# Where forty modulation blocks stand in the order of a fused two-part transformer kernel

## The chip, the cores and the metric

The kernel runs on one core of one Trainium2 chip, as one program written engine by engine: TensorE (matmuls), VectorE, ScalarE, GpSimd (called POOL in the profile) and SyncE (SP), which issues most of the loads. The engines are tied together by semaphores written by hand. The metric is the device time of one execution in microseconds. Times of stretches and instructions come from one profiled execution.

## The reference, cut to what matters

The reference is a diffusion-style block of two layers followed by a second stack of two layers, all in fp32, on 256 latent tokens (and 256 context tokens in the first part), width 1024. Only the first part matters here. Each of its layers takes six modulation vectors per token kind from one matrix product with the conditioning vector:

```python
for i in range(DEPTH):                       # DEPTH = 2
    mod_l = jnp.split((jax.nn.silu(c) @ w_mod[i] + b_mod[i])[:, None, :], N_MOD, axis=-1)
    mod_c = jnp.split((jax.nn.silu(c_ctx) @ w_mod[i] + b_mod[i])[None, None, :], N_MOD, axis=-1)
    h_l = modulate(rms_norm(x, norm1_g[i]), mod_l[0], mod_l[1])     # h * (1 + scale) + shift
    h_c = modulate(rms_norm(ctx, norm1_g[i]), mod_c[0], mod_c[1])
    y_l, y_c = mixer_i(h_l, h_c, ...)        # i = 0: differential attention, i = 1: neighbourhood attention
    x = x + mod_l[2] * y_l
    x = x + mod_l[5] * squared_relu_mlp(modulate(rms_norm(x, norm2_g[i]), mod_l[3], mod_l[4]), w_mlp1[i], w_mlp2[i])
    if i < DEPTH - 1:                        # the same for ctx, with mod_c
        ...
```

`w_mod[i]` is 1024 x 6144. The second part (feed-forward, a hybrid mixer, cross attention, feed-forward, twice) is not touched but for the place of some constants.

## The kernel before, in words

**Weights.** All weights pass through a ring of three slots of 8 KB a partition (`RING = 3`). The list `blocks` gives their order, and almost every block is 1 MB. SyncE goes through the list in order (lines 2792 to 2813); ahead of the load of block i it waits until block i-3 has been read. There are two kinds of blocks. A *split* block is turned into two parts for exact fp32 products: ScalarE writes the rounded high part `Wh` (`prepare`, line 1523), VectorE subtracts to get the low part `Wl` (line 2044), and the ring slot is free once both halves are done. There are two buffers of `Wh` and `Wl`. `prepare((0,))` does the first half of a block, `prepare((1,))` the second. ScalarE's `prepare` waits for the block's load and for the buffer of two blocks before. A *raw* block, which is what the modulation uses, is read by TensorE straight from the ring (`modulation_block`, line 956: 8 matmuls of 128x32 by 128x256, four at a time beside each other in the array), and its slot is free once TensorE has read it.

**Modulation.** `w_mod` of both layers makes 48 blocks of 256 columns. Eight are needed ahead of the first norm and come another way. The other 40 go through the ring. Their products gather in one PSUM bank, `mod_sum`, which is also the fourth bank of the pool A, so that pool is three banks wide as long as the modulation runs (`A.width = BANKS - 1`). They gather in groups (`MOD_GROUPS`); at a group's end ScalarE copies the bank (`copy_group`), TensorE turns it (`fold_group`), ScalarE copies again (`copy_folded`), and VectorE adds the bias (`add_group`).

**Where the 40 stand.** Twenty stand in the projections of the first layer: TensorE makes 16 tiles of queries and keys and then four value halves, and behind each of the first 20 steps one modulation block is read (`next_modulation(j)`, at the end of the loop body in `first_layer`). The other twenty stand in the first attention (`modulated`, five in eight steps). So all are read by about 318 us.

**A norm.** `norm` on TensorE sums the squares (line 767), from squares made by ScalarE (line 1534) and partly added by GpSimd. ScalarE takes logarithm and exponential for the reciprocal root (line 1581 and 1583; line 1557 and 1560 for the first norm of the second layer), VectorE adds a Newton step, and then eight tiles follow one by one: scaled by VectorE (line 2135), shifted and rounded by ScalarE (line 1567), the low half by VectorE (line 2142). The next projection takes the tiles as they come (line 802, `side_by_side`). While the residual is added ahead of a norm, ScalarE converts weights ahead of their use; the last call in that stretch does half a block, and the norm does the other half behind its root:

```python
                if (n + 1) * per == KT:
                    for k in range(n * per, KT):
                        square(k, tcols, (key, k))
                    prepare(last)                  # last = (0,)
```

The three norms that the change speaks of are ("n2", 0), ("n1", 1) and ("n2", 1): those ahead of the first feed-forward, of the second layer's projections and of the second feed-forward.

Of the kernel before, what the change touches and what calls it, by code (L numbers as in the profile page):

```python
# [45 lines left out]
QK_MOD = 20  # L46
# [52 lines left out]
def constant_pack():  # L99
# [10 lines left out]
    put("ones", np.ones((P, S)))  # L110
# [17 lines left out]
    put("minus", -np.ones((P, P)))  # L128
# [11 lines left out]
    qc, kc = p % GRID_W, t % GRID_W  # L140
    start = np.clip(qc - NA_COLS // 2, 0, GRID_W - NA_COLS)
    inside = (kc[None, :] >= start[:, None]) & (kc[None, :] < start[:, None] + NA_COLS)
    back = p // GRID_W * GRID_W + GRID_W - 1 - qc
    put("ncol", np.where(inside, 0.0, NEG)[back])
    half = HEAD // 2
    freq = np.power(np.float32(10000.0), -np.arange(half, dtype=np.float32) * np.float32(2.0 / HEAD)).astype(np.float32)
    put("freq", freq[p % half][:, None])
# [6 lines left out]
LATE_CONST = CONST["minus"][0]  # L154
# [132 lines left out]
def modulation_step(i):  # L287


    places = (0, 1, 3, 5, 6)  # L290
    n = QK_MOD + i // 8 * 5 + (places.index(i % 8) if i % 8 in places else -99)
    return n if QK_MOD <= n < LATER_MOD else None
# [21 lines left out]
def program(nc, I, out):  # L314
    ctx = ExitStack()
    with ctx:
# [91 lines left out]
        modtwo = big(12288, 2, 256)  # L408
        cT = big(12800, KT, 64)
        fold = BIG[:, 13312:13344]  # L410
        modt = big(13344, 2, 64)
# [84 lines left out]
        const_late = sem("const_late")  # L496
        mod_in = [sem(f"mod_in{k}") for k in range(KT)]
# [87 lines left out]

        def first_weights(i):
            w = I["a_w_qkv" if i == 0 else "b_w_qkv"][0]
            if i == 0:
                later = [columns_of_modulation(m) for m in range(LATER_MOD)]
                columns(w, 0, 256)  # L590
                for n in range(12):
# [13 lines left out]
            by_columns(I["a_w_o" if i == 0 else "b_w_o"][0], 0, D)  # L605
            if i == 1:
                late_bias.append(len(blocks))
            n = CHUNK * P
            for c in range(FF1 // n + 1):
                if c < FF1 // n:  # L610
# [56 lines left out]
        late_bias = []  # L667
# [94 lines left out]
        def _(pe):  # L762
# [342 lines left out]
            def near_attention(tag):  # L1105

                for s in range(len(NEAR_STEPS) + 3):
# [17 lines left out]
                    if s >= 3:  # L1125
# [5 lines left out]
                        for k in range(4):  # L1131
                            for m in range(2):
# [3 lines left out]
                                   v_full if k == 3 and m else None)  # L1136

            def first_layer(i):
                if i == 0:
                    modulation(0)  # L1140
                else:
                    norm(("n1", i), ALL)
                tiles = qk_tiles(i)
                order = len(tiles)
                for j in range(order + 2):
# [30 lines left out]
                    if i == 0:  # L1176
                        next_modulation(j)
                for n in range(2, 4):
                    values_half(value_tiles(i, 1), CTX_TOKS + LAT_TOKS, 512, n - 2)
                    if i == 0:  # L1180
                        next_modulation(order + n)
# [1659 lines left out]
```

## Time and profile before

| | us |
|---|---|
| median of 3 timed runs | 2639.97 (2639.59 to 2641.43) |
| profiled execution, its own time | 2636.35 |
| its span, first to last instruction | 2634.6 |
| TensorE busy in the span | 2504.4 |
| VectorE busy | 1702.7 |
| ScalarE busy | 1234.4 |
| GpSimd busy | 234.2 |

The mean granted clock of TensorE in the span is 0.984 of the full one. Loads move 148 GB/s on the mean. In the first 334 us, where the modulation blocks are read, the slices of the page show up to 274 GB/s. The second part, from about 1170 us on, is not changed.

### The profile page before, as it was taken

What the parts mean: (1) busy time and instruction counts of PE and PEld (TensorE: products, weight loads), DVE (VectorE), ACT (ScalarE), POOL (GpSimd) and SP (SyncE); (2) the same over time, 40 slices, a digit from 0 to 9 for tenths busy, and PEclk for the clock granted to TensorE, in tenths of its full rate; (3) what the DMA queues carried; (4) which work ended last, traced back from release to release, by engine and by line L of the source; (5) the groups of instructions that cost most, each with busy time, mean ns of one, the idle gap of its engine ahead of it and who ended that gap; (6) DMA issues with size and microseconds to landing.
All of it is one profiled execution on the core that took longest, in us unless ns stands there. A gap on an engine that the chain in (4) does not pass through costs nothing.

```text
span 2634.6 us, 41665 instructions
## 1 busy us (share of the span) xinstructions
PE 2504.4 (95%) x16871; PEld 2220.0 (84%) x16871; DVE 1702.7 (65%) x3153; ACT 1234.4 (47%) x2228; POOL 234.2 (9%) x277
## 2 busy tenths in 40 slices
PE   6999989999989999999999999999999999999998
PEld 4666578888877689999989979899899899798997
DVE  4664855545575666677657677776766576777764
ACT  3434733322255554554444455544544444555443
POOL 1000110000053310000010012000000100120001
PEclk9999999999989999999999999999999999999999
DMA  7656623232234335556564525465765644254654
GB/s 274 216 166 201 225 67 110 96 96 96 96 102 106 81 115 164 169 163 177 168 173 147 155 76 175 127 192 163 205 180 166 171 148 153 80 175 127 189 166 122
DMA packets 497135, 393.74 MB, mean 149 GB/s; under 512 B 26168, under 2 KB 464704, under 8 KB 496048
## 3 DMA queue, kind: packets, MB, share of 16 engines
q1 hardware_dynamic: 494144, 384.92, 48.3%
q0 software_dynamic: 2080, 3.53, 1.1%
q8 instruction: 134, 2.20, 0.4%
q10 hardware_dynamic: 720, 2.62, 0.3%
q14 instruction: 57, 0.47, 0.1%
HBM read 389.99 MB, written 1.05 MB: 148 GB/s over the span
## 4 chain that ended last, share of the span: by engine, by line
PE 85%; DVE 9%; ACT 3%; issue 1%; DMA 1%; POOL 1%; SPq 0%; DVEq 0%; ACTq 0%
PE pv L802 35%; PE pa L802 31%; PE pv L1266 6%; PE pv L767 4%; PE pv L1265 3%; DVE Wl L2044 3%; PE pa L767 2%; PE pa L772 1%; ACT Wh L1523 1%; DMA ring<-in_a_w_qkv_dram 1%; PE pa L956 1%; DVE HTl L2051 0%; POOL BIG L2764 0%; DVE TMP L2135 0%; DVE HTl L2029 0%
## 5 line engine op out<-in xcount | busy, mean ns | idle before, releaser
L2044 DVE TENSOR_TENSOR Wl<-ring,Wh 128x1024 fp32r<-128x1024 f32 (+4 forms) x688 | 757.9, 1142 | 268.9 <-ACT Wh L1523 265.3
L1523 ACT ACTIVATE Wh<-ring 128x1024 fp32r<-128x1024 f32 (+4 forms) x688 | 641.1, 980 | 495.1 <-PE pv L802 329.2
L802 PE MATMUL pa<-HTl,Wh 128*128 128x256 f32 (+1 forms) x1648 | 539.4, 327 | 37.6 <-DVE HTl L2142 23.6
L802 PE MATMUL pv<-HTl,Wh 128*128 128x256 f32 (+1 forms) x1872 | 539.0, 288 | 16.1 <-DVE T L2478 5.9
L802 PE MATMUL pv<-HTh,Wh 128*128 128x256 f32 (+1 forms) x1872 | 537.2, 287 | 0.0
L802 PE MATMUL pv<-HTh,Wl 128*128 128x256 f32 (+1 forms) x1872 | 537.2, 287 | 0.0
L802 PE MATMUL pa<-HTh,Wl 128*128 128x256 f32 (+1 forms) x1648 | 521.4, 316 | 0.0
L802 PE MATMUL pa<-HTh,Wh 128*128 128x256 f32 (+1 forms) x1648 | 521.1, 316 | 0.0
L802 PEld LDWEIGHTS pa<-HTl,Wh 128*128 128x128 f32 x1648 | 320.2, 194 | 71.5 <-issue 44.5
L802 PEld LDWEIGHTS pv<-HTl,Wh 128*128 128x128 f32 x1872 | 359.6, 192 | 21.8 <-issue 11.9
L802 PEld LDWEIGHTS pv<-HTh,Wh 128*128 128x128 f32 x1872 | 359.6, 192 | 2.6
L802 PEld LDWEIGHTS pv<-HTh,Wl 128*128 128x128 f32 x1872 | 359.7, 192 | 2.4
L802 PEld LDWEIGHTS pa<-HTh,Wl 128*128 128x128 f32 x1648 | 320.3, 194 | 20.2 <-issue 1.4
L802 PEld LDWEIGHTS pa<-HTh,Wh 128*128 128x128 f32 x1648 | 319.9, 194 | 18.3
L1266 PE MATMUL pv<-HID,Wh 128*128 128x512 f32 x704 | 246.9, 398 | 0.0
L2703 POOL TENSOR_TENSOR Pb<-Pb 128x256 f32<-128x256 f32 (+1 forms) x60 | 62.6, 1043 | 1453.0 <-ACT Pb L1534 1452.0
L1265 PE MATMUL pv<-HID,Wl 128*128 128x256 f32 x672 | 188.9, 281 | 0.0
L802 PE MATMUL pv<-HID1l,Wh 128*128 128x512 f32 (+1 forms) x512 | 172.0, 336 | 0.0
L802 PE MATMUL pv<-HID1h,Wl 128*128 128x512 f32 (+1 forms) x512 | 172.0, 336 | 0.0
L802 PE MATMUL pv<-HID1h,Wh 128*128 128x512 f32 (+1 forms) x512 | 172.0, 336 | 0.0
L2172 DVE SCALAR_TENSOR_TENSOR XT<-pv,MOD,XT 128x256 f32<-128x256 f32 x216 | 95.7, 479 | 112.0 <-PE pv L802 111.2
L1266 PEld LDWEIGHTS pv<-HID,Wh 128*128 128x128 f32 x704 | 130.5, 188 | 30.0
(277 smaller groups left out, 3308.7 us busy)
## 6 DMA issues: line engine op xcount, KB each, us to landing
ring<-in_ffn_w_gu_dram SPq DMA_DIRECT2D x176, 512.0 KB, 5.1
ring<-in_w_mlp_dram SPq DMA_DIRECT2D x64, 1024.0 KB, 5.3
ring<-in_ffn_w_down_dram SPq DMA_DIRECT2D x64, 704.0 KB, 4.6
ring<-in_w_in_dram SPq DMA_DIRECT2D x42, 1024.0 KB, 5.2
ring<-in_w_mod_dram SPq DMA_DIRECT2D x40, 1024.0 KB, 5.6
ring<-in_a_w_qkv_dram SPq DMA_DIRECT2D x12, 1024.0 KB, 5.3
ring<-in_b_w_qkv_dram SPq DMA_DIRECT2D x12, 1024.0 KB, 5.2
ring<-in_w_out_dram SPq DMA_DIRECT2D x8, 1024.0 KB, 5.0
```

The source lines that it names most:

```text
L767: m = nc.tensor.matmul(o, lhsT=lhsT, rhs=rhs, start=start, stop=stop)
L772: m = nc.tensor.transpose(o, x, C("ident"))
L802: m = nc.tensor.matmul(o, lhsT=x, rhs=y, start=first and j == 0, stop=last and j == 2)
L956: m = nc.tensor.matmul(mod_sum[32 * j:32 * j + 32, 0:256], lhsT=cT[:, k, 30 - 2 * at:62 - 2 * at], rhs=w[:, k, :], start=at == 0 and k < 4 ...
L1265: nc.tensor.matmul(b[:, 0:S], lhsT=wl[:, k, :], rhs=HID2h[:, kk, :], start=False, stop=False)
L1266: m = nc.tensor.matmul(b.rearrange("p (a n) -> p a n", a=2), lhsT=wh[:, k, :], rhs=HID2[:, :, kk, :], start=kk == 0, stop=kk == 2 * half - 1)
L1523: ins = nc.scalar.activation(Wh[rows, p % SPLIT, a:b], ring[rows, i % RING, a:b], ACT.Copy)
L2044: ins = v.tensor_tensor(Wl[rows, p % SPLIT, a:b], ring[rows, i % RING, a:b], Wh[rows, p % SPLIT, a:b].bitcast(F32), ALU.subtract)
L2172: m = v.scalar_tensor_tensor(XT[:, k, half], b[:, at:at + S], MOD[:, i, gate * KT + k, w:w + 1], XT[:, k, half], ALU.mult, ALU.add)
L2703: nc.gpsimd.tensor_tensor(a, a, squares(k)[:, 0:N], ALU.add).then_inc(sum_ready, 1)
```

## The change

Nine modulation blocks stay with the projections (`QK_PLACES`), 21 stand in the first attention, three behind each of the norms ("n2", 0), ("n1", 1) and ("n2", 1), and the fortieth behind the first linear of the second feed-forward. In the ring, the three stand between the first and the second block of the weights that follow the norm. In the projections a block is read ahead of the rotation's matmul and no longer behind it. There are five groups in place of four; the fourth is copied, folded and added in the second layer's attention, the fifth in the second feed-forward. So `mod_sum` is needed until then, and pool A stays three banks wide. The last value tile of the second layer goes through pool V and is copied by VectorE, as in the first layer. The buffers of the modulation move to the place of the constants that only the second part needs, which are loaded in the second feed-forward (`const_last`). The order of `prepare` calls ahead of the norms is not changed.

```diff
-QK_MOD = 20
+QK_PLACES = (0, 2, 4, 6, 8, 10, 12, 15, 17)
+QK_MOD = len(QK_PLACES)
+DIFF_MOD = 21
+HOLE_MOD = 3
...
-MOD_GROUPS = ((0, FIRST_MOD), (FIRST_MOD, 16), (FIRST_MOD + 16, 16), (FIRST_MOD + 32, 8))
-MOD_COPIED = {18: 2, 32: 3}
-MOD_FOLDED = {0: 1, 18: 2, 34: 3}
-MOD_ADDED = {2: 1, 23: 2, 36: 3}
+AFTER_DIFF = QK_MOD + DIFF_MOD
+AFTER_MLP = AFTER_DIFF + HOLE_MOD
+LAST_MOD = AFTER_MLP + HOLE_MOD
+MOD_GROUPS = ((0, FIRST_MOD), (FIRST_MOD, 16), (FIRST_MOD + 16, 8), (FIRST_MOD + 24, 12), (FIRST_MOD + 36, 4))
+MOD_COPIED = {10: 1, 23: 2}
+MOD_FOLDED = {10: 1, 23: 2}
+MOD_ADDED = {15: 1, 28: 2}
+NEAR_COPIED, NEAR_FOLDED, NEAR_ADDED = 2, 4, 6
...
+        def modulation_columns(m0, m1):
+            for m in range(m0, m1):
+                src, c = columns_of_modulation(m)
+                columns(src, c, 256, False)
...
-                    for src, c in later[2 * n:2 * n + 2] if n < 8 else later[8 + n:9 + n]:
-                        columns(src, c, 256, False)
-                for src, c in later[QK_MOD:]:
-                    columns(src, c, 256, False)
+                    for at, place in enumerate(QK_PLACES):
+                        if n == (place // 2 if place < 16 else place - 8):
+                            modulation_columns(at, at + 1)
+                modulation_columns(QK_MOD, AFTER_DIFF)
+                by_columns(I["a_w_o"][0], 0, D)
             else:
-                by_columns(w, 0, 2 * D)
+                by_columns(w, 0, 256)
+                modulation_columns(AFTER_MLP, LAST_MOD)
+                by_columns(w, 256, 2 * D)
...
+                elif c == 0:
+                    by_columns(I["w_mlp1"][i], 0, 256)
+                    first = LAST_MOD if i else AFTER_DIFF
+                    modulation_columns(first, first + HOLE_MOD)
+                    by_columns(I["w_mlp1"][i], 256, n)
+                    if i:
+                        modulation_columns(LAST_MOD + HOLE_MOD, LATER_MOD)
...
-            return [(V if i == 0 and t == 3 else A, ("v", i, c, t)) for t in range(4)]
+            return [(V if t == 3 else A, ("v", i, c, t)) for t in range(4)]
...
                     norm(("n1", i), ALL)
+                    for n in range(AFTER_MLP, LAST_MOD):
+                        next_modulation(n)
...
+                    if i == 0 and j in QK_PLACES:
+                        next_modulation(QK_PLACES.index(j))
                     if j >= 2 and i == 0:
                         pe.wait_ge(qn_ready, seen.more(qn_ready))
                         group(V, ("qr", i, j - 2), lambda b: b[:, 0:S], [(C("pairs"), tiles[j - 2][0][:, LAT], None)])
...
-                    if i == 0:
-                        next_modulation(j)
...
                 if i == 0:
-                    pe.wait_ge(mod_copied, len(MOD_GROUPS))
-                    A.width = BANKS
+                    A.width = BANKS - 1
                 norm(("n2", i), tc)
+                first = LAST_MOD if i else AFTER_DIFF
+                for n in range(first, first + HOLE_MOD):
+                    next_modulation(n)
...
+                            if i and (c, j) == (0, 0):
+                                for n in range(LAST_MOD + HOLE_MOD, LATER_MOD):
+                                    next_modulation(n)
+                        if i and c == 1:
+                            fold_group(4)
+                            A.width = BANKS
...
-                for _ in range(4 if i else 1):
-                    prepare()
+                if i:
+                    for _ in range(3):
+                        prepare()
+                    copy_in(value_tiles(i, 0)[3][1], Va[:, 3, 0:512], lambda b: b[:, 0:512])
+                prepare()
+                copy_in(value_tiles(i, 1)[3][1], Va[:, 3, 512:D], lambda b: b[:, 0:512])
...
+                if i in last_consts:
+                    sp.wait_ge(mod_added, len(MOD_GROUPS))
+                    sp.dma_start(con[:, LAST_CONST:CONST_W], I["pack"][:, LAST_CONST:CONST_W]).then_inc(const_last, 16)
```

## Rows read from the trace of the kernel before

**Rows 1.** The page, the chain that ended last: shares of the span by engine
```profile
PE 85%; DVE 9%; ACT 3%; issue 1%; DMA 1%; POOL 1%; SPq 0%; DVEq 0%; ACTq 0%
```
**Rows 2.** Waits of TensorE: engine, line waited for: us in total, times, longest
```profile
PE pa L802 <- DVE HTl L2142: 23.6, 4, 6.8
```
**Rows 3.** Timeline, first hole: start us, us, engine, line, operation [idle before <-releaser]
```profile
372.83 1.13 PE L767 MATMUL pa<-Lb,con 128*128 128x512 f32 x2 [0.77 <-ACT Lb L1534]
380.44 0.77 PE L802 MATMUL pa<-HTl,Wh 128*128 128x512 f32 x1 [6.48 <-DVE HTl L2142]
...
385.70 0.45 PE L802 MATMUL pa<-HTl,Wh 128*128 128x512 f32 x1
...
372.69 1.04 ACT L1523 ACTIVATE Wh<-ring 128x1024 fp32r<-128x1024 f32 x1
374.00 0.69 ACT L1581 ACTIVATE RS<-pa,con 128x512 f32<-128x512 f32 x1 [0.27 <-PE pa L767]
...
392.97 0.37 SPq L2803 DMA_DIRECT2D ring<-in_w_mlp_dram  x1
```
**Rows 4.** Release of a slot and the next load; landing times (330 to 700 us; page)
```profile
308.54 1.07 PE L956 MATMUL pa<-ring,BIG 128*32 128x256 f32 x16
309.67 0.37 SPq L2803 DMA_DIRECT2D ring<-in_a_w_o_dram  x1
DMA to landing us min/median/max: 4.9/5.1/6.2
ring<-in_w_mod_dram SPq DMA_DIRECT2D x40, 1024.0 KB, 5.6
```
**Rows 5.** Timeline, second hole, TensorE and ScalarE
```profile
733.13 1.04 PE L767 MATMUL pa<-Lb,con 128*128 128x512 f32 x2
740.07 0.55 PE L802 MATMUL pa<-HTl,Wh 128*128 128x256 f32 x1 [5.90 <-DVE HTl L2142]
...
732.89 1.04 ACT L1523 ACTIVATE Wh<-ring 128x1024 fp32r<-128x1024 f32 x1
734.20 0.69 ACT L1557 ACTIVATE RS<-pa,con 128x512 f32<-128x512 f32 x1 [0.27 <-PE pa L767]
```
**Rows 6.** Timeline, third hole, TensorE and ScalarE
```profile
958.78 0.70 PE L767 MATMUL pa<-Lb,con 128*128 128x256 f32 x2 [0.18 <-ACT Lb L1534]
963.92 0.55 PE L802 MATMUL pa<-HTl,Wh 128*128 128x256 f32 x1 [4.43 <-DVE HTl L2142]
...
958.64 1.04 ACT L1523 ACTIVATE Wh<-ring 128x1024 fp32r<-128x1024 f32 x1
959.58 0.46 ACT L1581 ACTIVATE RS<-pa,con 128x256 f32<-128x256 f32 x1
```
**Rows 7.** Projections: chain of waits (start, us, what), then the timeline
```profile
57.83 5.16 DMA ring<-in_a_w_qkv_dram
70.41 1.00 PE pa L956 x16
71.41 5.67 PE pa L802 x24
...
63.02 2.01 ACT L1523 ACTIVATE Wh<-ring 128x1024 fp32r<-128x1024 f32 x2 [4.29 <-DMA ring<-in_a_w_qkv_dram]
69.71 0.70 PE L767 MATMUL pv<-BIG,con 128*128 128x256 f32 x2 [2.82 <-DVE BIG L2345]
180.41 0.70 PE L767 MATMUL pv<-BIG,con 128*128 128x256 f32 x2 [4.42 <-DVE BIG L2345]
```
**Rows 8.** Timeline, end of the first attention
```profile
313.74 1.07 PE L956 MATMUL pa<-ring,BIG 128*32 128x256 f32 x16
317.27 1.05 ACT L1523 ACTIVATE Wh<-ring 128x1024 fp32r<-128x1024 f32 x1
326.06 0.52 PE L767 MATMUL pa<-BIG 128*128 128x16 f32 x4
```
**Rows 9.** Timeline of VectorE, start of the neighbourhood attention
```profile
878.48 0.42 DVE L2281 CUSTOM_DVE_ANT_0 Lb<-pv,con 128x256 f32<-128x256 f32 x1
```

More of the change, by code:

```diff
@@ L109, in constant_pack @@
     put("ident", np.eye(P))
-    put("ones", np.ones((P, S)))
+    put("ones", np.ones((P, P)))
     put("block", (p[:, None] // HEAD == p[None, :] // HEAD) * 1.0)
@@ L126, in constant_pack @@
     put("eps", np.full((P, 1), EPS))
-    put("minus", -np.ones((P, P)))
+    t = np.arange(S)
+    qc, kc = p % GRID_W, t % GRID_W
+    start = np.clip(qc - NA_COLS // 2, 0, GRID_W - NA_COLS)
+    inside = (kc[None, :] >= start[:, None]) & (kc[None, :] < start[:, None] + NA_COLS)
+    back = p // GRID_W * GRID_W + GRID_W - 1 - qc
+    put("ncol", np.where(inside, 0.0, NEG)[back])
+    half = HEAD // 2
+    freq = np.power(np.float32(10000.0), -np.arange(half, dtype=np.float32) * np.float32(2.0 / HEAD)).astype(np.float32)
+    put("freq", freq[p % half][:, None])
     pb = np.zeros((P, P))
@@ L139, in constant_pack @@
     put("ncausal", np.where(t[None, None, :] <= tok[:, :, None], 0.0, NEG).reshape(P, 2 * S))
[L140 to L147, printed above, removed]
     return np.concatenate(parts, 1).astype(np.float32)
@@ L153 @@
 PACK = np.concatenate([PACK, np.zeros((P, 512), np.float32)], 1)
-LATE_CONST = CONST["minus"][0]
+LATE_CONST = CONST["ncol"][0]
+LAST_CONST = CONST["halves"][0]
 class Pool:
@@ L407, in program, with spare @@
         posi = over("posi", [P, S], where["BIG"] + 4 * 12032, I32)
[L408 to L411, printed above, removed]
+        def spare(at, tiles, width):
+            return con[:, LAST_CONST + at:LAST_CONST + at + tiles * width].rearrange("p (t n) -> p t n", n=width)
+        modtwo = spare(0, 2, 256)
+        cT = spare(512, KT, 64)
+        modt = spare(1024, 2, 64)
+        fold = con[:, LAST_CONST + 1152:LAST_CONST + 1184]
         MODW = over("MODW", [P, 2048], where["SQ"])
@@ L588, in first_weights @@
             if i == 0:
-                later = [columns_of_modulation(m) for m in range(LATER_MOD)]
                 columns(w, 0, 256)
@@ L1136, in near_attention @@
                                    v_full if k == 3 and m else None)
+                    if s == NEAR_FOLDED:
+                        fold_group(3)
             def first_layer(i):
@@ L1175, in first_layer @@
                         values_half(value_tiles(i, 0), CTX_TOKS + LAT_TOKS, 512, 0)
-                    if i == 0:
-                        next_modulation(j)
                 for n in range(2, 4):
                     values_half(value_tiles(i, 1), CTX_TOKS + LAT_TOKS, 512, n - 2)
-                    if i == 0:
-                        next_modulation(order + n)
+                    if i == 0 and order + n in QK_PLACES:
+                        next_modulation(QK_PLACES.index(order + n))
                 if i == 0:
@@ L1774, in first_layer @@
                             rounded(HID1h[:, c % 2, j, 0:N], TMP[:, j % 2, 0:N])
+                        if i and c == 0:
+                            copy_group(4)
+                        if i and c == 1:
+                            copy_folded(4)
                     if c == FF1 // P // CHUNK and i == DEPTH - 1:
@@ L2323, in first_layer @@
                 else:
-                    gains(1, 0, 1)
+                    gains(1, 0)
                     v.tensor_copy(gq[:, 5:6], gq[:, 4:5]).then_inc(am_ready, 1)
@@ L2369, in first_layer @@
                     near_attention(("att", i))
+                    gains(1, 1)
                     N, tc = S, LAT
@@ L2387, in first_layer @@
                             rest(HID1h[:, c % 2, j, 0:N], HID1l[:, c % 2, j, 0:N], t)
+                        if i and c == 1:
+                            add_group(4)
                     if c == FF1 // P // CHUNK and i == DEPTH - 1:
```

26 lines of the change are left out of this document (15 added, 11 removed).

## The prediction

> **What bounds the kernel now.** I read the page first: TensorE holds 85% of the chain that ended last, so the end moves by what it executes in line and by what makes it stand [rows 1]. The waits of TensorE say where it stands: the longest stand there is the one for the low half of the normalised activations, line 2142, 23.6 us in four times [rows 2]. One of the four is the first norm at the start. The other three are the "holes" behind the later norms, and the timeline gives each: TensorE sums the squares (line 767), then stands until the first matmul of the next projection. That is 6.5 us from 373.96 to 380.44 [rows 3], 5.9 us in front of 740.07 [rows 5], 4.4 us in front of 963.92 [rows 6]. The change puts three modulation blocks of 1 MB into each. So I read next what ScalarE does in the hole [rows 3], since the normalised tiles come through it, and then the weight queue [rows 4]. In every hole ScalarE converts the first half of a weight block (line 1523) directly ahead of the logarithm that starts the root (line 1581, or 1557 in the second hole).
>
> **What leaves the projections.** In the chain of waits a modulation block costs 1.00 us in line between two groups of the projection [rows 7]. Twenty stood there, nine stay. The eleven that go were behind tiles 1, 3, 5, 7, 9, 11, 13, 14, 16 and behind the last two value halves. The block behind tile 15 runs inside the 4.42 us stand in front of 180.41, and it stays, with that stand. At the start there is more: the third weight block was issued at 57.83, because two modulation blocks stood ahead of it in the ring and it waited for the second weight block to be split; ScalarE stood 4.29 us for it, and TensorE stood 2.82 us in front of 69.71 [rows 7]. With one modulation block ahead, its slot is that of the first weight block, split by 41.3, so ScalarE converts it some 4.3 us sooner. TensorE then starts tile 2 1.0 us sooner, and after its 5.67 us, the square sums (0.86) and one block (1.0) finds its data there: tile 3 starts near 67.6 in place of 71.41, 3.8 us gained with the first removed block in it. The other ten are 10 x 1.00. Sum: -13.8 us. Bounds: -10 (the stand comes back) to -15.
>
> **What the first attention gains and loses.** It takes 21 blocks where it had 20; one is 1.0 us of TensorE, but it falls into the thin tail of the attention, and one fold of 0.52 us leaves there [rows 8]; together +0.5, between 0 and +1. A new wait is more: the slot of the first output-projection block is that of the third block from the end. That was the block of step 27, read by 309.61, with the load issued at 309.67 [rows 4]. Now it is the block of step 29, read at 313.74 + 1.07 = 314.81. The load lands 5.1 us later, at 320.0, and ScalarE wants it at 317.27 [rows 8]. Behind that conversion on ScalarE stand the copy of the turned probabilities and the exponentials of the last unit, and TensorE waits for both. ScalarE stands 2.7 us; I take +2.2 on the path, between 0 and +3.5.
>
> **What the three holes cost.** The three blocks themselves (3 x 1.0 us) fit into stands of 4.4 to 6.5 us. What does not fit is what stands behind them in the ring. The order is now: first weight block, three modulation blocks, second weight block, and the ring has three slots. The second weight block takes the slot of the first modulation block, and that one is read only behind the square sums, since TensorE has it in its order behind the norm. SyncE issues no load until the slot is free. But this second weight block is the very one whose first half ScalarE converts ahead of the logarithm: ScalarE converts in the order of the ring, it converts the third and fourth block of the output projection beside the first two linears (as `square_block` has it), the first up block beside the third, and at the fourth comes half of the second up block, at 372.69. The queue agrees: the load that needs this block's slot, three places on, is not issued before 392.97, in the hole's end, when both halves are split [rows 3]. So the conversion, done ahead of the sums until now, becomes a link of the chain: square sums, one modulation block, load, half a conversion, logarithm.
> - Read of the first modulation block: 1.00 [rows 7].
> - Issue by SyncE: 0.06, from 309.61 to 309.67 [rows 4].
> - Load of 1 MB: 4.9 to 6.2, median 5.1 in the stretch of the feed-forward; 5.6 for the modulation blocks, which were often issued two at a time, as two others follow here [rows 4]. I take 5.2, near the weight blocks' own.
> - Half a conversion: 1.04 [rows 3].
> Sum 7.3 us. In the first hole the logarithm began 0.04 us behind the sums; in the second 0.03; in the third 0.1 behind the sums too, as the conversion itself ended there [rows 3, 5, 6]. So +7.3, +7.3 and +7.2. All that follows in the hole (root, first tile, low half) moves as a whole, and TensorE with it: 3 x 7.3 = +21.8 us. The block's three microseconds of work hide in the longer stand. Bounds: with loads of 4.9 and 6.2 it is 7.0 to 8.3 each, +21 to +25; a load slowed by the two behind it is a rival below.
> A page on this: the Trainium skill, "DMA: Bandwidth & Descriptors", section "Anatomy of one DMA", says that the engines that move data never wait on semaphores, and that the wait is done by the sequencer that issues. The issue 0.06 us behind the block's last matmul agrees. Its fit there, 2.0 us plus the bytes at 436 GB/s, made for the other kind of queue, would give an estimate of 4.4 us for a load and 2.4 us less over the three holes; the rows of this queue say 4.9 at the least.
>
> The clock: behind each hole TensorE begins at 1.2 GHz, with twelve 512-column matmuls from 380.44 to 385.70, 0.44 us each [rows 3], where 24 take 5.67 us, 0.24 each, at 2.4 GHz [rows 7]. The blocks come at the head of the hole and some 10 us of idleness follow, longer than the 6.5 us behind which it began slow, so I give nothing back here. If it stayed at 2.4 GHz, the twelve slow steps of the first hole would shrink by 12 x 0.2 = 2.4 us, less where VectorE's low halves come later.
>
> **Smaller parts.** The fourth block behind the third norm stands behind the first up-projection, in full sight: +1.0. A tenth group (one more fold, copy and addition) in the feed-forward: the fold is 0.52 us of TensorE [rows 8]; +0.3, between 0 and +1. The fold, copy and additions in the neighbourhood attention lie on engines with hardly a gap: +0.7, between 0 and +1.5. In the second layer VectorE now copies the last value tile, and in its order the split of a weight block stands ahead of that copy; TensorE's first scores wait for the copy. VectorE began on the scores at 878.48, when that split was done [rows 9]. ScalarE, without its own last copy, begins that conversion 0.5 us sooner, then come 0.6 for the copy and 0.6 to the first score: +0.8, between 0 and +3. One accumulator bank fewer in this stretch: a group of four tiles has its bank three tiles back, and ScalarE copies a tile within one tile's 2.7 us or more, so nothing, at most +2. The late constants (0.9 MB) move from 58 us into the second feed-forward, where the ring is loaded some ten microseconds ahead: nothing. The gains of the last norm move behind the attention, where VectorE is idle.
>
> **The sum.** -13.8 + 0.5 + 2.2 + 21.8 + 1.0 + 0.3 + 0.7 + 0.8 = +13.5 us. The profiled execution took 2636.35 us with a span of 2634.6, 1.75 around it; it becomes 2649.9. The median of the timed runs, 2639.97, is 3.6 above the profiled one, so I forecast 2653.5 us.
>
> **Rivals.**
> A. Faster. The loads are no link of the chain: if the second weight block were in the ring ahead of the norm, or ScalarE took the logarithm ahead of the conversion, the holes would cost nothing and swallow nine blocks. For it: the stands are longer than the blocks. Against it: the order on ScalarE in all three holes [rows 3, 5, 6] and a ring of three. It decides at one point, when the conversion starts against the square sums. Price: +13.5 - 21.8 = -8.3, 2631.7 us. Chance 0.09.
> B. Much slower. The load that ScalarE waits for shares the channels with the two issued 1.0 and 2.0 us behind it. For it: loads issued in pairs have a median 0.5 us longer than single ones. Against it: none in the feed-forward took over 6.2 us [rows 4]. If two more megabytes were moved beside it at its own rate, half a load's time more, 2.6 us, for each hole and as much for the output projection's first block, 4 x 2.6: +10, 2664 us; it decides from loads of 7 us and more. Chance 0.15.
> C. About no change. The chain in the holes holds, but less of it is seen: the stand in front of 180.41 goes (-4.4), and the stall in the first attention hides (-2.2), with the small terms at nothing (-2.8). +4, 2644 us. Chance 0.10.
> D. The forecast as summed, with its terms within their bounds: 0.66; its own range is 2648 to 2659.
>
> **The numbers.** A change of 0.2% (5.3 us) is about what a measurement of this kernel can tell from none; that is 2634.7 to 2645.3. D and B are slower, with a third of C: 0.66 + 0.15 + 0.03 = 0.84. Same: the rest of C, 0.07. Faster: A, 0.09. The range takes D whole, the upper part of C and the lower part of B, and leaves A out: 2643 to 2662.
>
> **What would show it.** In the changed trace: in each hole three blocks right behind the square sums; the load of the weight block issued within 0.1 us of the first block's end; ScalarE's conversion beginning 5 us later, released by the DMA; the logarithm behind that; a stand of TensorE of about 11 us in the first hole less three for the blocks. In the projections a period of two tiles of 14.9 in place of 15.9 us, and no stand near 69. On ScalarE near step 30 of the first attention a wait for the output-projection block. The forecast is wrong if the logarithm follows the square sums within 0.1 us in the holes.

## The result, and the profile after

The changed kernel takes 2660.91 us (median of 4 runs, 2659.22 to 2662.25), against 2639.78 (2639.39 to 2641.43) for the kernel before beside it: 1.0077 times as long, 95% interval 1.0065 to 1.0089. That is slower by 21.1 us, where 13.5 were forecast. Its profiled execution took 2661.44 us, 25.1 more than that of before. The result lies inside the stated range of 2643 to 2662, but 1.1 us under its top and above the 2648 to 2659 that the summed forecast had for itself.

The shares of the chain of the changed kernel, from its page, and then its waits of TensorE (engine, line waited for: us in total, times, longest):

```profile
PE 84%; DVE 8%; ACT 3%; DMA 2%; issue 2%; POOL 1%; SPq 0%; DVEq 0%; ACTq 0%; POOLq 0%
```

```profile
PE pa L832 <- DVE HTl L2190: 38.3, 4, 11.3
PE pv L797 <- POOL BIG L2820: 11.5, 10, 2.1
...
PE pv L797 <- DVE BIG L2395: 4.4, 1, 4.4
```

The share of the DMA is 2% where it was 1% [rows 1], and the stand for the low half has grown from 23.6 to 38.3 us [rows 2]; with the 9 us of blocks that now lie in it, that is 24 us more. Lines have moved by some 30 to 60: 802 is 832, 767 is 797, 956 is 986, 1523 is 1565, 2142 is 2190, 2764 is 2820.

The second hole, in the chain of waits of the changed kernel (start, us, what):

```profile
730.66 1.96 PE pa L797 x4
732.62 1.04 PE pa L986 x16
733.68 5.25 DMA ring<-in_b_w_qkv_dram
...
738.95 1.06 ACT Wh L1565
...
745.76 8.37 PE pa L832 x45
```

Square sums, one modulation block, load, half a conversion: the chain runs through them in this order. Next, the load in the chain of the third hole, and the fourth block in sight behind the first linear:

```profile
967.69 5.66 DMA ring<-in_w_mlp_dram
...
987.00 1.00 PE pa L986 x16
```

The first hole in the timeline of the changed kernel, as in [rows 3]: TensorE resumes 15.20 us behind the start of the last sums, where it was 7.61, and ScalarE stood for the load.

```profile
364.18 1.12 PE L797 MATMUL pa<-Lb,con 128*128 128x512 f32 x2 [0.77 <-ACT Lb L1576]
379.38 0.77 PE L832 MATMUL pa<-HTl,Wh 128*128 128x512 f32 x1 [11.35 <-DVE HTl L2190]
...
372.00 1.06 ACT L1565 ACTIVATE Wh<-ring 128x1024 fp32r<-128x1024 f32 x1 [7.87 <-DMA ring<-in_w_mlp_dram]
372.96 0.67 ACT L1623 ACTIVATE RS<-pa,con 128x512 f32<-128x512 f32 x1
```

Where the 25.1 us of the two profiled executions lie, from the start times of the same instruction in both traces (before, after):

| stretch, up to | before | after | shift | this stretch |
|---|---|---|---|---|
| first scores of the first attention | 231.48 | 216.78 | -14.7 | -14.7 |
| first output projection | 326.43 | 317.45 | -9.0 | +5.7 |
| last square sums | 372.83 | 364.18 | -8.65 | +0.35 |
| first hole's end | 380.44 | 379.38 | -1.06 | +7.6 |
| last square sums | 733.13 | 731.60 | -1.53 | -0.5 |
| second hole's end | 740.07 | 745.76 | +5.69 | +7.2 |
| last square sums | 958.78 | 965.93 | +7.15 | +1.5 |
| third hole's end | 963.92 | 978.66 | +14.74 | +7.6 |
| sums of the memory's norm, start | 1056.09 | 1072.90 | +16.8 | +2.1 |
| their logarithm | 1059.82 | 1078.24 | +18.4 | +1.6 |
| first mixer, logarithms around it | 1362.40, 1647.18 | 1380.80, 1668.93 | +21.75 | +3.35 |
| second mixer, the same | 2086.25, 2370.91 | 2107.99, 2396.04 | +25.1 | +3.4 |

The last two rows were not forecast, and nothing that was meant to change lies in them. Beside TensorE's matmuls, whose durations follow its clock, only one kind of instruction has another duration in the mixers, two lines of GpSimd. Costliest groups of GpSimd by form, kernel before (total us, then mean ns of one):

```profile
L2769 POOL TENSOR_TENSOR TMP<-TMP,con 128x512 f32<-128x512 f32 x10 | 11.2, 1120 | 9.0 <-ACT TMP L1912 8.9
L2764 POOL TENSOR_TENSOR BIG<-BIG,con 128x512 f32<-128x512 f32 x10 | 10.9, 1091 | 388.8 <-DVE BIG L2569 388.8
```

and the same two lines of the changed kernel:

```profile
L2825 POOL TENSOR_TENSOR TMP<-TMP,con 128x512 f32<-128x512 f32 x10 | 13.1, 1308 | 8.5 <-ACT TMP L1960 8.5
L2820 POOL TENSOR_TENSOR BIG<-BIG,con 128x512 f32<-128x512 f32 x10 | 12.7, 1266 | 390.4 <-DVE BIG L2625 390.4
```

Both multiply with the table `before` of the constants. The change has reordered the constants, and the table begins at word 1667 of `con` where it began at 1666. TensorE waits for the first of the two lines: 11.5 us above, and before:

```profile
PE pv L767 <- POOL BIG L2764: 9.2, 8, 1.8
```

The two lines are 3.7 us longer in all, and the two mixers 6.7. In each mixer TensorE stands 1.0 us more, and its same 2020 matmuls are busy for 2.4 us more (270.2 and 272.6 us in the first), at a mean granted clock of 0.98 where it was 0.99. So most of the 6.7 us comes by the clock and not by the stands themselves.

### The profile page after: what moved, and what is told of

Its sections match the earlier page's. It is cut to its first block, busy times and chain, and to the rows that moved or that the text cites. A ratio compares the mean times of both kernels' runs of the same rounds, so it can differ in the third digit from the quotient of the medians.

```text
span 2659.7 us, 41687 instructions
## 1 busy us (share of the span) xinstructions
PE 2509.8 (94%) x16875; PEld 2228.6 (84%) x16875; DVE 1704.2 (64%) x3159; ACT 1234.1 (46%) x2228; POOL 238.9 (9%) x277
## 4 chain that ended last, share of the span: by engine, by line
PE 84%; DVE 8%; ACT 3%; DMA 2%; issue 2%; POOL 1%; SPq 0%; DVEq 0%; ACTq 0%; POOLq 0%
PE pv L832 34%; PE pa L832 31%; PE pv L1308 6%; PE pv L797 4%; PE pv L1307 3%; PE pa L797 2%; DVE Wl L2092 2%; ACT Wh L1565 2%; PE pa L802 1%; DMA ring<-in_a_w_qkv_dram 1%; PE pa L986 1%; POOL BIG L2820 0%; DMA ring<-in_w_mlp_dram 0%; DVE HTl L2099 0%; DVE Lb L2331 0%
## 5 line engine op out<-in xcount | busy, mean ns | idle before, releaser
L832 PE MATMUL pa<-HTl,Wh 128*128 128x256 f32 (+1 forms) x1648 | 542.4, 329 | 52.0 <-DVE HTl L2190 38.3
L832 PEld LDWEIGHTS pa<-HTh,Wh 128*128 128x128 f32 x1648 | 321.5, 195 | 18.4
```

The costliest lines, as they stand in the source:

```text
L832: m = nc.tensor.matmul(o, lhsT=x, rhs=y, start=first and j == 0, stop=last and j == 2)
```

## The experiments

Ratios are against the kernel before on the same chip, whose median was 2639.5 to 2640.0 us; the changed kernel, on its own chip, was 2660.91 (1.0077). "Less" and "more" below are against this 2660.91, where no other kernel is named.

| kernel | median (lowest to highest) | ratio to before, 95% |
|---|---|---|
| second block split behind the tiles | 2640.84 (2637.81 to 2643.77) | 1.0008, 0.9999 to 1.0017 |
| two blocks ahead of it, one behind | 2645.90 (2640.39 to 2646.56) | 1.0019, 1.001 to 1.0028 |
| one column more | 2661.83 (2660.24 to 2663.4) | 1.0086, 1.0072 to 1.01 |
| kernel before, table at an odd word | 2648.99 (2646.55 to 2651.55) | 1.0036, 1.0022 to 1.0049 |
| twenty places (one run) | 2659.61 | |
| fifteen columns more | 2652.42 (2651.84 to 2654.82) | 1.005, 1.0037 to 1.0064 |
| output block one step later | 2656.74 (2655.87 to 2658.31) | 1.0066, 1.0053 to 1.0078 |
| value tile ahead of the split | 2658.97 (2657.11 to 2660.62) | 1.0074, 1.0061 to 1.0086 |
| all of it together | 2626.62 (2625.95 to 2627.32) | 0.9952, 0.9938 to 0.9965 |
| the same, four blocks in a hole | 2633.41 (2630.61 to 2634.9) | 0.9974, 0.9963 to 0.9984 |

### The conversion behind the tiles

```diff
                     for k in range(n * per, KT):
                         square(k, tcols, (key, k))
-                    prepare(last)
+                    if key not in HOLES:
+                        prepare(last)
...
-                if rest:
+                if rest and shift is None:
                     prepare((1,))
...
                     shifted(shift, LAT if key == ("n1", 1) else tcols, layer)
+                    if rest:
+                        prepare()
```

with the same move on VectorE (`prepare()` behind `normed`). `HOLES` names the three stretches.

> The kernel after, but at the three norms with blocks in the hole ScalarE and VectorE split the whole second weight block behind the normalised tiles, and no half of it ahead of the logarithm. The ring and its loads are as in the kernel after. Theory of the prediction (a load becomes a link of the chain because ScalarE's conversion stands ahead of the logarithm): the logarithm follows the square sums at once, each hole is 7.3 us shorter, TensorE may wait up to 1 us for the block behind its first linear; the time falls by 19 to 22 us, to about 2640. Rival 'the blocks themselves': what lengthens the holes is the three blocks on TensorE and their megabytes on the channels, and the conversion is beside the point; then the holes keep most of their length and the time falls by less than 6 us.

2640.84 us, 20.1 less. The timeline of TensorE in this kernel, first hole:

```profile
364.19 1.12 PE L798 MATMUL pa<-Lb,con 128*128 128x512 f32 x2 [0.77 <-ACT Lb L1577]
371.79 0.47 PE L833 MATMUL pa<-HTl,Wh 128*128 128x512 f32 x1 [3.75 <-DVE HTl L2194]
385.52 0.50 PE L833 MATMUL pa<-HTl,Wh 128*128 128x512 f32 x1 [0.54 <-DVE Wl L2096]
```

TensorE resumes 7.60 us behind the start of the last sums, as it did before the change (7.61), with the three blocks between. The second hole takes 7.33 us by the same measure and the third 4.76, where before it was 6.94 and 5.14 [rows 5, 6]; the three add up to 19.69 us in both kernels. So the nine blocks cost nothing there. The ring, the loads and the blocks are those of the changed kernel; only the conversion has moved. So the rival that the blocks and their traffic lengthen the holes falls. The price of the later split is a wait of 0.54 us behind the first linear here and of 0.85 in the third hole.

### Two blocks ahead of the second weight block

```diff
                     by_columns(I["w_mlp1"][i], 0, 256)
-                    modulation_columns(first, first + HOLE_MOD)
-                    by_columns(I["w_mlp1"][i], 256, n)
+                    modulation_columns(first, first + HOLE_MOD - 1)
+                    by_columns(I["w_mlp1"][i], 256, 512)
+                    modulation_columns(first + HOLE_MOD - 1, first + HOLE_MOD)
```

and likewise for the second layer's projections; TensorE reads the third block behind the first linear.

> The kernel after, but in the ring two modulation blocks stand between the first and second weight block, and the third behind the second; TensorE reads that one behind the first linear. The order on ScalarE is as in the kernel after. Theory of the prediction: the second weight block now has the slot of the first weight block, which is split some 7 us ahead of the square sums (355.2 against 362.4 in the first hole), so it lands ahead of the conversion and the holes go back to their old length, less 22 us; three blocks come into sight, plus 3.0. The time falls by 18 to 20 us, to about 2642. Rival 'order on ScalarE alone': the conversion ahead of the logarithm costs its time wherever the block stands in the ring; then the time rises by the three visible blocks, to about 2664.

2645.90 us, 15.0 less; expected were 18 to 20. TensorE in the first hole of this kernel:

```profile
372.96 0.77 PE L836 MATMUL pa<-HTl,Wh 128*128 128x512 f32 x1 [4.62 <-DVE HTl L2198]
386.58 1.07 PE L990 MATMUL pa<-ring,con 128*32 128x256 f32 x16
```

The last sums began at 365.36 and TensorE resumes 7.60 us later, 7.33 in the second hole (726.93 to 734.26) and 7.61 in the third (954.39 to 962.00). So two holes have nearly their old length (7.61 and 6.94) with ScalarE's order untouched, and the third is 2.5 us longer than before (5.14). Its chain of waits says why:

```profile
948.80 2.37 DVE Wl L2100 x2
...
951.19 5.49 DMA ring<-in_w_mlp_dram
...
956.71 1.06 ACT Wh L1573
```

In the third hole VectorE splits the first weight block only 3 us ahead of the sums, so the load behind it is still late, by 2.36 us of ScalarE. I had read that lead off the first hole alone. With the visible third blocks it is 22.4 - 0.4 - 2.5 - 3.0 = 16.5, near the measured 15. The link is thereby shown from both ends: it goes when the conversion moves, and it goes when the load moves, as far as the load gets ahead.

### Where the table lies

First, one unused column behind `freq` in the changed kernel (table at word 1668), and one ahead of `before` in the kernel before (word 1667, and `ncol` at an odd word too):

```diff
     put("freq", freq[p % half][:, None])
+    put("gap", np.zeros((P, 1)))
```

> One unused column is put into the constants behind freq, so that the tables of the second part (halves, later, upto, before, ncausal) begin at an even 4-byte word of con again; nothing else is changed against the kernel after. Theory 'placing': each of the two mixers of the second part, which the change doesn't touch, became 3.35 us longer because GpSimd multiplies with the table before, which has moved from word 1666 to word 1667, and that multiplication takes 1.27 us in place of 1.09. Then these multiplications take 1.09 us again and the time falls by 6 to 7 us, to about 2654. Rival 'late load': the mixers are longer because the tables are loaded late or because TensorE's granted clock fell there for another reason; then the multiplications stay at 1.27 us or the time stays within 1 us of 2661.

> The kernel before with one unused column ahead of the table before in the constants, so that this table begins at an odd word; no other change. Theory 'placing': GpSimd's multiplications with it take 1.27 us in place of 1.09, each mixer becomes 3.3 us longer, and the time rises by 6 to 7 us to about 2646. Rival 'late load': no change, within 1 us of 2640.

The first stayed at 2661.83 us, the second rose by 9.5 to 2648.99. GpSimd's line in each, groups by form as above:

```profile
L2821 POOL TENSOR_TENSOR BIG<-BIG,con 128x512 f32<-128x512 f32 x10 | 12.7, 1269 | 388.9 <-DVE BIG L2626 388.9
```

```profile
L2765 POOL TENSOR_TENSOR BIG<-BIG,con 128x512 f32<-128x512 f32 x10 | 12.7, 1266 | 389.1 <-DVE BIG L2570 389.1
```

The kernel before gets the slow multiplication, and longer mixers (+3.8 and +3.4 us between the logarithms), from one column alone: the placing makes it, and no late load. But my rule, even or odd, is wrong: 1668 is as slow as 1667. Between the two profiled executions lie 12.6 us, since that of the kernel before was a quick one. Of these 7.3 are in the mixers. Another 2.1 come ahead of 183 us, where TensorE stayed longer at the lower clock: the granted clock is 0.72 against 1.00 in the window 70 to 76 us, behind a stand of 2.11 us where it was 2.82, and 0.50 against 0.72 from 180 to 186 us, behind the same stand of 4.42 us. A further 1.6 are in the memory's norm, whose matmuls read a table that has not moved; more on this below.

So the twenty multiplications each got a place of their own in one run:

```diff
-                        nc.gpsimd.tensor_tensor(z, z, C("before"), ALU.mult).then_inc(z_one, 1)
+                        nc.gpsimd.tensor_tensor(z, z, moved(l, 0, h), ALU.mult).then_inc(z_one, 1)
```

> The kernel after, in which each of GpSimd's twenty multiplications with the table before reads 512 words of con from another place: words 1648 to 1657 in the first mixer (first line for heads 0 to 4, second line for heads 0 to 4), 1658 to 1667 in the second. The values are then those of neighbouring columns, so the masks are wrong; the work is the same. So far the table at word 1666 gave 1.09 us, at 1667 and 1668 1.27 us. Theory 'two in four': the multiplication is fast only where the start is word 2 of four (8 bytes past a multiple of 16); then 1650, 1654, 1658, 1662 and 1666 take 1.09 us and all others 1.27. Theory 'two in sixteen': only 1650 and 1666 are fast. Rival 'not the place': all twenty take 1.27 us, and the place of the table is not what decides.

Timeline of GpSimd in this kernel, first mixer (words 1648, 1649, 1653, 1650, 1654, 1651, 1655, 1652, 1656, 1657 in this order):

```profile
1548.54 1.27 POOL L2827 TENSOR_TENSOR BIG<-BIG,con 128x512 f32<-128x512 f32 x1 [167.03 <-DVE BIG L2625]
1557.36 1.09 POOL L2827 TENSOR_TENSOR BIG<-BIG,con 128x512 f32<-128x512 f32 x1 [7.55 <-DVE BIG L2625]
1558.46 1.09 POOL L2832 TENSOR_TENSOR TMP<-TMP,con 128x512 f32<-128x512 f32 x1
1565.85 1.09 POOL L2827 TENSOR_TENSOR BIG<-BIG,con 128x512 f32<-128x512 f32 x1 [6.29 <-DVE BIG L2625]
1566.90 1.09 POOL L2832 TENSOR_TENSOR TMP<-TMP,con 128x512 f32<-128x512 f32 x1
1575.04 1.27 POOL L2827 TENSOR_TENSOR BIG<-BIG,con 128x512 f32<-128x512 f32 x1 [7.05 <-DVE BIG L2625]
1576.26 1.34 POOL L2832 TENSOR_TENSOR TMP<-TMP,con 128x512 f32<-128x512 f32 x1
1583.42 1.26 POOL L2827 TENSOR_TENSOR BIG<-BIG,con 128x512 f32<-128x512 f32 x1 [5.82 <-DVE BIG L2625]
1584.64 1.26 POOL L2832 TENSOR_TENSOR TMP<-TMP,con 128x512 f32<-128x512 f32 x1
1590.19 1.09 POOL L2832 TENSOR_TENSOR TMP<-TMP,con 128x512 f32<-128x512 f32 x1 [4.28 <-ACT TMP L1960]
```

1649, 1650, 1653, 1654 and 1657 take 1.09 us, 1648, 1651, 1652, 1655 and 1656 take 1.26 to 1.34. The second mixer repeats it: 1.09 at 1658, 1661, 1662, 1665, 1666, and 1.27 to 1.33 at 1659, 1660, 1663, 1664, 1667. All three of my theories fall, for the pattern is one or two past a multiple of four words. The whole multiple of four is slow. Why, no run here tells.

Last, the changed kernel with fifteen unused columns (table at word 1682, two past a multiple of four):

> The kernel after with fifteen unused columns behind freq, so that the table before begins at word 1682, two past a multiple of four, as it did at 1666; nothing else differs from the kernel after. The look with twenty places gave 1.09 us for starts one or two past a multiple of four and 1.27 to 1.34 for the other two. Theory 'placing': GpSimd's multiplications take 1.09 us again, each mixer gets back its 3.35 us, and the time falls by 6 to 7 us to about 2654. Rival 'the mixers' stands are of the clock': the multiplications are fast again and the mixers keep more than half of their 3.35 us; 2658 or more.

2652.42 us, 8.5 less. Its waits of TensorE:

```profile
PE pv L798 <- POOL BIG L2821: 9.1, 8, 1.8
```

The stand for GpSimd is back at 9.1 us from 11.5, and between the logarithms the mixers take 284.5 and 284.6 us, as before (284.8 and 284.7) and not the 288.1 of the changed kernel. Between the profiled executions lie 9.0 us, 7.1 of them in the mixers. Their matmuls are busy for 270.0 us each again (272.6 and 272.5 in the changed kernel), so the clock came back with the multiplications: the rival of this run is not borne out.

### The first attention

```diff
-OUT_SPLITS = {30: 0, 31: 1, 33: 0, 35: 1}
+OUT_SPLITS = {31: 0, 32: 1, 33: 0, 35: 1}
```

> The kernel after, with the two halves of the first output-projection block split one step of the first attention later, at steps 31 and 32 in place of 30 and 31. Theory of the prediction: the block lands at 307.3 there, ScalarE had wanted it at 304.5 and stood 2.76 us, and the copy of the turned probabilities, for which TensorE waits, stood behind it. One step later the block is there or nearly, ScalarE stands under 0.5 us, and TensorE's stand of 2.87 us in front of 308.88 goes, with the 1.0 us by which the eight matmuls behind it took longer at the lower granted clock: 3 to 4 us less, about 2657. Rival 'thin tail': the end of the first attention is bound by another chain (the heads' norms), and the time stays within 1 us of 2661.

2656.74 us, 4.2 less. In the changed kernel (timeline):

```profile
307.29 1.06 ACT L1565 ACTIVATE Wh<-ring 128x1024 fp32r<-128x1024 f32 x1 [2.76 <-DMA ring<-in_a_w_o_dram]
308.88 2.08 PE L797 MATMUL pa<-BIG,PT 128*128 128x128 f32 x8 [2.87 <-ACT PT L1642]
```

and with the later split:

```profile
309.14 1.16 PE L797 MATMUL pa<-BIG,PT 128*128 128x128 f32 x8 [1.23 <-ACT PT L1642]
...
307.54 1.06 ACT L1565 ACTIVATE Wh<-ring 128x1024 fp32r<-128x1024 f32 x1
```

ScalarE no longer stands for the block, TensorE stands 1.23 us where it stood 2.87, and the eight matmuls behind take 1.16 us and not 2.08. The lower clock lasts for more than these eight: from 308.88 to 313.40 us the granted clock is 0.50 in the changed kernel, and 1.00 all through the same work of the kernel with the later split. Over this work, up to the first output projection, the two differ by 4.0 us (305.36 to 317.45, 305.97 to 314.07), with 56 matmuls in each. TensorE stands 1.4 us less and is busy for 2.6 us less (8.62 and 6.06). So the clock behind the stand cost more than the stand.

### The start of the neighbourhood attention

```diff
-                prepare()
                 copy_in(value_tiles(i, 1)[3][1], Va[:, 3, 512:D], lambda b: b[:, 0:512])
+                prepare()
```

for the second layer alone.

> The kernel after, with VectorE copying the last value tile of the second layer ahead of the weight split and no longer behind it. The tile is ready at 879.8 and was copied at 883.25; TensorE stood 4.40 us for it and then ran twelve matmuls at the lower clock in 4.86 us. Theory: TensorE's first scores start some 3 us sooner, VectorE begins on them when its split is done, 2.2 us sooner than in the kernel after, as in the kernel before; the time falls by 2 to 3 us, to about 2658.5. Rival 'the chain is ScalarE's': what follows depends on the exponentials and their order, and under 1 us is gained.

2658.97 us, 1.9 less than the changed kernel, at the edge of what these runs can tell (the two ratios' intervals overlap). In the changed kernel, and then with the copy ahead:

```profile
884.19 4.86 PE L797 MATMUL pv<-BIG 64*128 64x512 f32 x12 [4.40 <-DVE BIG L2074]
```

```profile
880.63 1.99 PE L797 MATMUL pv<-BIG 64*128 64x512 f32 x8 [0.99 <-DVE BIG L2074]
...
884.12 2.03 PE L797 MATMUL pv<-BIG 64*128 64x512 f32 x4 [1.50 <-DVE nm L2331]
...
879.68 0.69 DVE L2074 COPY BIG<-pv 128x512 f32<-128x512 f32 x1 [6.77 <-PE pv L832]
```

The stand of 4.40 us is 0.99, VectorE splits the weight block behind the copy, and it comes to the scores at 883.11 in place of 885.56. But little of these 2.45 us lasts. The first eight matmuls take 1.99 us, the next four 2.03, so the lower clock has only moved back; the granted clock is 0.86 from 890 to 900 us, where it was 1.00. ScalarE's first copy of turned probabilities comes 2.46 us sooner (889.77 and 892.23), its second only 0.51 (897.88 and 898.39), and so it stays to the end of the attention. As this execution was 0.4 us behind at the second hole's end, the change of order is worth 0.9 us in the trace: the rival's size. Most of the rest is the memory's norm, whose matmuls took 2.83 us here and 4.44 in the changed kernel, which this edit doesn't touch. That the copy is worth the measured 1.9 us is not shown.

### All together

> The kernel after with all that was found, together: the second weight block split behind the normalised tiles in the three holes (20.1 us alone), the output-projection block one step later, the last value tile copied ahead of the split, and fifteen unused columns ahead of the second part's tables, so that the table before begins at word 1682, sixteen words on from where it was fast. If the parts add up: 2660.9 - 20.1 - 3.5 - 2.3 - 6.7 = 2628, from 2625 to 2632, which would be some 12 us under the kernel before. If the placing isn't what the mixers' 6.7 us come from, 2635. If the stands only move elsewhere, 2640 as with the first part alone.

2626.62 us: 34.3 under the changed kernel, where the parts alone sum to 20.1 + 4.2 + 1.9 + 8.5 = 34.7, and 0.48% under the kernel before. So the kernel keeps most of what the move of the blocks was worth in the projections, 14.7 us. The mean granted clock is 0.986 (0.978 in the changed kernel, 0.984 before).

### Four blocks in a hole

```diff
-DIFF_MOD = 21
-HOLE_MOD = 3
+DIFF_MOD = 19
+HOLE_MOD = 4
```

> The combined kernel, with four modulation blocks in each hole and 19 in the first attention; so none stands behind the first up-projection any more. Theory: where no conversion waits for the ring, a block in a hole costs nothing up to the length of the hole (6.5, 5.9 and 4.4 us). The block in sight goes (-1.0) and two blocks at the end of the first attention (-1 to -2, that tail being thin): 2624, from 2622.5 to 2626. Rival 'four are too many': in the third hole four blocks fill 4.0 of 4.4 us, and the second weight block, whose slot is that of the second modulation block, comes later, so that TensorE waits for it behind its first linear; 2627 to 2632.

2633.41 us, 6.8 more than with three: the rival's size, but not its mechanism. TensorE's waits, and the first hole in the timeline of this kernel:

```profile
PE pa L988 <- DMA ring<-in_w_mod_dram: 13.3, 3, 6.2
```

```profile
362.26 1.13 PE L799 MATMUL pa<-Lb,con 128*128 128x512 f32 x2 [0.77 <-ACT Lb L1578]
372.35 1.93 PE L988 MATMUL pa<-ring,con 128*32 128x256 f32 x16 [6.24 <-DMA ring<-in_w_mod_dram]
```

The fourth block has the slot of the first, which is read behind the sums; TensorE, which takes the blocks in order, stands for its load, in the first and the third hole with the tiles of the norm already there. The stands are 6.24, 3.57 and 3.54 us. The limit is the ring's three slots and not the length of the hole. The two blocks that left the end of the first attention gave nothing: the logarithm of the first hole comes at 363.43, with 21 blocks at 361.81. Those 1.6 of the 7.1 us between the two profiled executions lie ahead of the holes, and no run explains them.

## Why the prediction was right, and where not

**The holes.** Right in place, order and size. Forecast +21.8, the traces give 7.6 + 7.2 + 7.6 = 22.4. Of its terms: the load was issued at 733.68, 0.02 us behind the block in the chain; it took 5.25 and 5.66 us (5.2 taken). The logarithm followed the conversion, not the sums. Rival B wanted loads of 7 us and more, and none of these is; rival C wanted the stand of 4.42 us gone, and it is there. Rival A, which rested on a conversion that doesn't wait for the ring, is what the kernel with the later split is. The fit of the Trainium skill ("DMA: Bandwidth & Descriptors", "Anatomy of one DMA"), an estimate of 4.4 us for a load by a formula made for the other kind of queue, would have given 2.4 us less over three holes; the rows of this queue disagree, with 5.25 to 5.66.

**The projections.** Forecast -13.8, measured -14.7. The chain of waits of the changed kernel:

```profile
65.80 1.00 PE pa L986 x16
66.80 0.63 PE pv L797 x2
67.43 5.46 PE pa L832 x24
...
82.16 5.48 PE pa L832 x24
...
96.92 5.46 PE pa L832 x24
```

Tile 3 starts at 67.43 (71.41 before, 67.6 forecast), the stand near 69 is gone, and that of 4.42 us is there with 4.4. Two tiles take 14.75 us, where 14.9 was forecast; some 0.15 us in each of six periods makes the 0.9. What goes with it is that a group of 24 takes 5.47 us and not 5.67 [rows 7] now that the modulation block no longer stands directly ahead of it. No run separates the two.

**The first attention.** Mis-sized: +2.7 forecast, +5.7 measured. The wait for the output-projection block is there, 2.76 us (2.7 forecast), but I put 2.2 on the path and the kernel with the later split gets back 4.2. The step that was mis-sized is this term: it priced the stand and left out the clock behind it, by which the same matmuls were busy for 2.6 us more (granted 0.50 from 308.88 to 313.40). The rest, 5.7 - 4.2 = 1.5, is the extra block and its neighbours (0.5 forecast); no run separates it.

**The smaller parts.** The fourth block cost its 1.00. The second layer's attention with its fold and its start: +1.5, the sum that was forecast (0.7 + 0.8), but by luck: the shift grows from 5.7 us at the second hole's end to 7.1 at VectorE's first scores (878.48 and 885.56), so the start took 1.4 and the fold with its copy and additions 0.1. In the second feed-forward 1.1 us are left beside the fourth block (0.3 forecast for the tenth group); not separated.

**The clock.** Behind the second and third hole TensorE began at 1.2 GHz, as forecast (granted 0.50 from 745.76 to 750 and from 978.66 to 984 us); behind the first it was 0.65 on the mean from 379.38 to 384.9, so the higher level came within that stretch. Not forecast is the memory's norm: the same stand in both kernels, and the twelve matmuls behind it at either level. Before, then after:

```profile
1056.09 2.83 PE L767 MATMUL pa<-Pb,con 128*128 128x256 f32 x12 [2.55 <-ACT Pb L1534]
```

```profile
1072.90 4.44 PE L797 MATMUL pa<-Pb,con 128*128 128x256 f32 x12 [2.55 <-ACT Pb L1576]
```

The granted clock was 1.00 in the window 1055 to 1065 us of before and 0.83 in that from 1071 to 1081 of after. It is 1.6 us that the change's own work doesn't explain, and the other traces show that the change isn't needed for it. The kernel before with one column more took 4.51 us for these matmuls behind the same stand of 2.55 us, and the changed kernel with the value tile copied ahead took 2.83. Of the twelve profiled executions ten took 4.26 to 4.51 us and two took 2.83, one of them that of the kernel before. What tips it stays open.

**The constants.** Here the prediction failed: "the late constants ... nothing" priced their load and not their place. The reordering of a table cost 6.7 us in the traces (8.5 by the median of the kernel with fifteen columns), a third of the whole result, in a part of the kernel that I called unchanged. What the runs showed in its place is that GpSimd's multiplications take 1.27 us for 1.09, and that TensorE's clock behind them makes most of the cost. Without it the result would have been near 2652.4, beside the 2653.5 of the sum. That this is so near is partly luck: in the profiled executions 25.1 - 6.7 = 18.4 us are left where 13.5 were forecast, and the offset below hides the rest.

**The sum.** From 13.5 forecast to 25.1 in the profiled executions: mixers 6.7, first attention 3.0, memory's norm 1.6, second feed-forward 0.8, holes 0.6, projections -0.9, the stretches between -0.2. In the medians it is 21.1, since the profiled execution of before lay 3.4 us under its median and that of the changed kernel 0.5 above its own; the offset of 3.6 that I carried over from the one to the other did not hold. A quick execution of before fits this: against the kernel with one column more, that execution was 2.1 us ahead by 183 us and 1.6 more at the memory's norm, both at a higher granted clock. So some of the differences in the table of stretches, of the size of 1 to 2 us, are between two executions and not between two kernels.

## What to carry to other kernels

Ahead of putting work into a stand, ask which slot its data takes and what is loaded into that slot next; then look whether any engine wants that next thing before the stand's own chain. Here three blocks were free and the order of one conversion cost 20 us. Where a constant table moves, compare the duration of every operation that reads it, by form and in the stages that the change doesn't touch. Price the clock behind a new stand of TensorE as well: here taking 1.4 us of standing away gave back 4.0, and multiplications that were 3.7 us longer in all cost 6.7. Where a gain is about 2 us, follow it through the trace to the end before naming its cause: the earlier copy gained 2.45 us, of which most was gone 10 us later.

## What the runs showed of the hardware

GpSimd's product of two fp32 tiles of 128x512 takes 1.09 us if the second operand starts one or two words past a multiple of four (in words of `con`, which the program places at a multiple of 32 bytes), and 1.26 to 1.34 us if it starts at the multiple or three past; in twenty places without an exception, and for the first operand in two different tiles, whose own places were not varied. The Trainium skill, "GPSIMD Engine Reference", "Elementwise — side-by-side cycle accounting", states about 2.6 cycles an element for two inputs, by which 512 elements, at the 1.2 GHz of its own example, would be estimated at 1.11 us. The fast places agree; the page names no dependence on the place, which is worth up to a quarter more here.
